# Second attention of a two-block network: two projections turned to feature-major, groups of heads placed inside the projection chunks, three bias tables built in an earlier layer

## The diff under test

The neighbourhood queries and keys (chunks 3 to 6) are multiplied feature-major: weights held still, activations streamed, again 48 matmuls of 256 columns a chunk. ACT and DVE write the sums straight into `q_t` and `k_t`; four of the seven `turn_heads` and four of the nine `copy` go. The groups' order becomes `NA_ORDER`: all four windowed groups first, then the four neighbourhood groups. Groups 0 to 3 stand inside chunks 4 to 8 on PE. All scores use one pair of banks (`SCORE_BANK`). Three of four `near_bias` move to rounds 5, 6 and 7 of `ffn1`, and `rpb_landed` is split in two for it; the fourth stands at the start of `na`. The last group's `mix` stands behind the first 12 matmuls of `project`.

```diff
+        NA_ORDER = ((0, 0), (0, 1), (1, 0), (1, 1), (0, 2), (0, 3), (1, 2), (1, 3))
...
-        def score_bank(st, n):
-
-            return 2 if st == "swa" or n >= 6 else 2 * (n % 2)
+        SCORE_BANK = 2
+        NEAR_BIASES_AT = {5: (1, 1), 6: (1, 0), 7: (0, 1)}
...
             def score(st, n):
...
+                    e.wait_ge(*qk_lo(st, f"q{g['g']}"))
+                    e.wait_ge(*qk_lo(st, f"k{max(g['g'] - 1, 0)}"))
+                    if n == 0:
+                        e.wait_ge(*copied(st, 0))
+                    else:
+                        e.wait_ge(*biased(st, n - 1))
...
+                def features(n, f):
+
+                    s, b = (NA + n) % SLOTS, QKV_BANKS["na"][n]
+                    if f == 0:
+                        open_chunk(n)
+                    hi, lo = w8(whi[s]), w8(wlo[s])
+                    out, cols = ps[:, b, f * T:(f + 1) * T], slice(f * P, (f + 1) * P)
+                    for k in range(KT):
+                        e.matmul(out, hi[:, k, cols], acthi[:, k, :], start=k == f == 0, stop=False, skip_group_check=True)
+                        e.matmul(out, hi[:, k, cols], actlo[:, k, :], start=False, stop=False, skip_group_check=True)
+                        last = e.matmul(out, lo[:, k, cols], acthi[:, k, :], start=False, stop=k == KT - 1, skip_group_check=True)
...
+                score("na", 4)
+                tokens(8, 1)
+                mix("na", 2)
+                turn_probs("na", 3)
+                score("na", 5)
+                mix("na", 3)
+                upper_rows(0, 0)
+                turn_probs("na", 4)
+                score("na", 6)
+                mix("na", 4)
+                upper_rows(0, 1)
+                turn_probs("na", 5)
+                score("na", 7)
+                mix("na", 5)
+                upper_rows(1, 0)
+                turn_probs("na", 6)
+                mix("na", 6)
+                upper_rows(1, 1).then_inc(*multiplied.up(NA + 9))
+                turn_probs("na", 7)
                 free.clear()
-                project("na", NA + 9, 5, lambda p: out_lo("na", 4 + p), True)
+                e.wait_ge(*out_lo("na", 5))
+                project("na", NA + 9, 5, lambda p: out_lo("na", 4 + p), True, lambda: mix("na", 7))
...
+                hi(c0 + 10)
+                exps(4)
                 copy(8)
...
+                mix(2)
+                turn(3)
+                exps(5)
+                mix(3)
                 hi(c0 + 11)
-                mix(N_GROUPS - 1)
+                turn(4)
+                exps(6)
+                mix(4)
+                turn(5)
+                exps(7)
+                mix(5)
+                turn(6)
+                mix(6)
+                turn(7)
+                mix(7)
...
+                    if st == "ffn1" and t in NEAR_BIASES_AT:
+                        near_bias(*NEAR_BIASES_AT[t])
...
+                normalise(3)
+                weigh(4)
+                rest(2)
                 lo(c0 + 10)
-                rest(N_GROUPS - 2)
+                normalise(4)
+                weigh(5)
+                rest(3)
+                normalise(5)
+                weigh(6)
+                rest(4)
+                normalise(6)
+                weigh(7)
+                rest(5)
                 lo(c0 + 11)
-                rest(N_GROUPS - 1)
+                normalise(7)
+                rest(6)
+                rest(7)
                 project("na", c0 + 9, 5)
```

More of the change, by code:

```diff
@@ L973, in na @@
                 first_token_chunks(4, NA)
[L974 to L990, removed]
+                free[QKV_BANKS["na"][2]] = copied("na", 0)
+                take(QKV_BANKS["na"][2])
@@ new lines, in na @@
+                turn_probs("na", 0)
+                score("na", 2)
+                features(6, 1)
+                mix("na", 0)
+                turn_probs("na", 1)
+                tokens(7, 0)
+                score("na", 3)
+                tokens(7, 1)
+                mix("na", 1)
+                turn_probs("na", 2)
+                tokens(8, 0)
+                score("na", 4)
[3 more added lines that the diff above has]
+                score("na", 5)
@@ L1469, in copy, with features @@
                     e.activation(qkv[:, :, first:first + WIDE], bank2(QKV_BANKS["na"][n]), ACT.Copy).then_inc(*copied.up("na", n))
[L1471 to L1474, removed]
+                def features(n):
+                    dest, first = (q_t, 4 + 2 * (n - 3)) if n < 5 else (k_t, 2 + 2 * (n - 5))
+                    e.wait_ge(*multiplied(c0 + n))
+                    e.activation(dest[0][:, first:first + 2, :], bank2(QKV_BANKS["na"][n]), ACT.Copy).then_inc(*qk_hi.up("na", NA_FEATURE_KEYS[n]))
@@ L1481, in na @@
-                turn_heads("na", "q3", 3, q_t, 6)
-                copy(6)
+                turn_heads("na", "q1", 6, q_t, 2)
+                features(4)
+                hi(c0 + 7)
+                exps(0)
+                exps(1)
+                features(5)
+                hi(c0 + 8)
+                turn(0)
+                exps(2)
+                features(6)
+                mix(0)
+                turn(1)
                 hi(c0 + 9)
-                turn_heads("na", "k1", 4, k_t, 2)
-                turn_heads("na", "k2", 5, k_t, 4)
@@ L1486, in na @@
-                exps(0)
+                exps(3)
                 copy(7)
-                exps(1)
-                turn(0)
+                mix(1)
+                turn(2)
+                hi(c0 + 10)
+                exps(4)
                 copy(8)
[L1491 to L1497, removed]
-                hi(c0 + 11)
@@ L2158, in na, with features @@
                 weigh, normalise, rest = attend("na")
[L2159 to L2164, removed]
+                def features(n):
+                    dest, first = (q_t, 4 + 2 * (n - 3)) if n < 5 else (k_t, 2 + 2 * (n - 5))
+                    turn_heads("na", NA_FEATURE_KEYS[n], QKV_BANKS["na"][n], dest, first)
+                lo(c0 + 2)
@@ L2173, in na @@
-                turn_heads("na", "k1", 4, k_t, 2)
-                turn_heads("na", "k2", 5, k_t, 4)
+                features(4)
+                lo(c0 + 7)
                 weigh(1)
                 normalise(0)
[L2177 to L2183, removed]
-                lo(c0 + 10)
```

153 lines of the change are left out of this document (93 added, 60 removed).

## The program it belongs to

```python
h = x @ w_in                       # 1024 -> 2304
qa, ka, va, qb, kb, vb = split(h)  # 512, 128, 128, 512, 512, 512 columns
oa = windowed_gqa_sink(rope(qa), rope(ka), va, sink)   # 8 query heads, 2 key heads
ob = neighborhood_attention(qb, kb, vb, rpb)           # 8 heads, 16-column window, bias table rpb
out = concat([oa, ob]) @ w_out     # 1024 -> 1024
x = layer_norm(alpha * x + out)
```

## Baseline

| | |
|---|---|
| median of 3 runs | 1285.94 us (1285.27 to 1287.49) |
| span of the profiled execution | 1285.8 us |
| PE busy (matmul) | 1257.6 us, 98% |
| DVE busy | 894.3 us, 70% |
| ACT busy | 710.5 us, 55% |
| stage `na` on PE | about 566 to 671 us of the span |

### Profiler output for the unedited kernel

The page is one execution under the profiler, slowest core; times in us unless marked ns, Lnnn a source line. Parts: engine busy times, 40 slices in busy tenths (PEclk is TensorE's granted clock), DMA queues, the critical chain, the costliest instruction groups (busy, mean ns, idle before and its releaser), DMA issues.

```text
span 1285.8 us, 19465 instructions
## 1 busy us (share of the span) xinstructions
PE 1257.6 (98%) x7940; PEld 1124.0 (87%) x7940; DVE 894.3 (70%) x1148; ACT 710.5 (55%) x909; POOL 161.8 (13%) x171
## 2 busy tenths in 40 slices
PE   9999999999999999999999999999999999999997
PEld 8889888888789888899888888889999989988886
DVE  6866656566866666567877566678899876866666
ACT  5446554455765555544854444447997873544442
POOL 0000000005804000010010000020326332100000
PEclk9999999999999999999999999999999989999999
DMA  8675666645249766666146555545444325655551
GB/s 278 204 229 176 208 196 190 191 152 189 67 115 215 222 186 187 190 182 214 47 158 235 196 196 196 187 143 162 138 159 133 131 99 191 203 196 197 196 190 39
DMA packets 214888, 224.52 MB, mean 175 GB/s; under 512 B 7312, under 2 KB 192016, under 8 KB 214672
## 3 DMA queue, kind: packets, MB, share of 16 engines
q1 hardware_dynamic: 211472, 213.41, 52.0%
q10 hardware_dynamic: 2304, 7.77, 1.8%
q0 software_dynamic: 1024, 2.10, 1.0%
HBM read 222.20 MB, written 1.05 MB: 174 GB/s over the span
## 4 chain that ended last, share of the span: by engine, by line
PE 85%; DVE 7%; ACT 3%; issue 1%; POOL 1%; DMA 1%; SPq 0%; DVEq 0%; ACTq 0%; POOLq 0%
PE ps L528 21%; PE ps L755 18%; PE ps L519 12%; PE ps L539 8%; PE ps L549 5%; PE ps L717 5%; PE ps L1115 3%; PE ps L511 3%; DVE wlo L1762 2%; PE ps L500 2%; PE ps L502 2%; PE ps L501 2%; ACT whi L1230 1%; DVE ssm_taps L2248 1%; PE ps L1096 1%
## 5 line engine op out<-in xcount | busy, mean ns | idle before, releaser
L1762 DVE TENSOR_TENSOR wlo<-raw,whi 128x2048 fp32r<-128x2048 f32 x199 | 456.4, 2299 | 125.6 <-ACT whi L1230 124.9
L1230 ACT ACTIVATE whi<-raw 128x2048 fp32r<-128x2048 f32 x202 | 385.2, 1909 | 87.0 <-PE ps L755 30.0
L528 PE MATMUL ps<-act,whi 128*128 128x512 f32 x1200 | 285.3, 390 | 0.4 <-DVE sum_sb L1905 0.4
L528 PEld LDWEIGHTS ps<-act,whi 128*128 128x128 f32 x1200 | 223.1, 188 | 45.7 <-DVE sum_sb L1905 0.7
L519 PEld LDWEIGHTS ps<-act,wlo 128*128 128x128 f32 x1416 | 180.8, 191 | 6.8 <-DVE wlo L1762 1.0
L519 PE MATMUL ps<-act,wlo 128*128 128x256 f32 x1416 | 184.0, 283 | 0.6 <-DVE wlo L1762 0.6
L1287 ACT ACTIVATE low_sb<-ps 128x512 f32<-128x512 f32 x88 | 52.4, 596 | 200.9 <-PE ps L519 200.9
L539 PE MATMUL ps<-whi,act 128*128 128x256 f32 x736 | 135.0, 287 | 1.1 <-DVE act L1843 1.1
L539 PEld LDWEIGHTS ps<-whi,act 128*128 128x128 f32 x736 | 114.8, 193 | 2.9 <-DVE act L1843 1.3
L1905 DVE TENSOR_TENSOR sum_sb<-ps,low_sb 128x512 f32<-128x512 f32 x88 | 60.4, 687 | 76.7 <-ACT low_sb L1287 76.7
L755 PE MATMUL ps<-whi,hidhi 128*128 128x512 f32 x336 | 104.2, 391 | 0.1
(11 more groups left out here) (238 smaller groups left out, 1858.6 us busy)
## 6 DMA issues: line engine op xcount, KB each, us to landing
raw<-in_mlp_w SPq DMA_DIRECT2D x128, 512.0 KB, 4.4
raw<-in_ffn_w_gate_up SPq DMA_DIRECT2D x88, 512.0 KB, 5.2
raw<-in_ssm_w_in SPq DMA_DIRECT2D x50, 512.0 KB, 4.8
raw<-in_ffn_w_down SPq DMA_DIRECT2D x44, 512.0 KB, 5.0
raw<-in_conv_w_in SPq DMA_DIRECT2D x24, 512.0 KB, 4.7
raw<-in_attn_w_in SPq DMA_DIRECT2D x18, 512.0 KB, 4.9
raw<-in_ssm_w_out SPq DMA_DIRECT2D x16, 512.0 KB, 4.3
raw<-in_attn_w_qkv SPq DMA_DIRECT2D x12, 512.0 KB, 4.4
```

What stands on the lines that cost most here:

```text
L528: e.matmul(bank2(b + f), hi[:, k, f * P:(f + 1) * P], act[:, :, k, :], start=k == 0, stop=False, skip_group_check=True)
L1230: e.activation(whi[s][:, :], raw[s][:, :], ACT.Copy).then_inc(*rounded.up(c))
L1762: e.tensor_tensor(wlo[s][:, :], raw[s][:, :], f32(whi[s][:, :]), ALU.subtract).then_inc(*split_by_vector.up(c))
```

## Measured

The kernel now needs 0.65% more time.

The changed kernel takes 1294.2 us (median of four runs, 1291.86 to 1296.11), the kernel before 1285.61 us; the ratio of the runs is 1.0065, with a 95% interval of 1.0051 to 1.008. Between the medians it is slower by 8.6 us. The forecast was 1295.5, with a range of 1290 to 1299.

What follows compares the result with a forecast made beforehand. PE was taken to bound the stage nearly everywhere, with DVE and ACT almost level from 626 to 646 us. Span 1285.8, plus 7.1 for the order and 2.5 for the clock, plus 0.1, gave 1295.5 us, range 1290 to 1299.

Steps and rivals of the forecast that it cites:

- What the change removes: Second attention: sixteen PE transposes go, 1.74 us; projections and moved bias builds count for nothing, biases at most 3.7 us.
- no difference: Projections on PE: still 48 matmuls of 256 columns a chunk with held and streamed sides exchanged, so no time change.
- The first step: Second attention: PE finishes score(4) at 627.35, so DVE's weigh(4) starts at about 627.4, with PE later than DVE.
- The second step: Late groups on DVE and ACT: one group follows another in 5.88 us, before 3.44, against 4.2 of PE work.
- the ring: Late groups' cycle of weigh, exps, mix, rest and normalise on DVE and ACT, nothing overlapping: 5.88 us, setting the pace.
- The third step: End of the late groups: with a copy and two weight remainders added, turn_probs(7) starts at 656.1, 8.2 us late.
- The two remainders: DVE's lo(NA+10) behind weigh(4) and lo(NA+11) ahead of normalise(7), 2.28 us each, added to the late groups' time.
- The fourth step: From turn_probs(7) to the MLP: PE idles 2.6 us for chunk NA+12; MLP starts at 678.0, stage 7.1 us longer.
- The fifth step: PE's clock: falls to half speed after idles of 4.7 us at mix(4) and 2.6 at chunk NA+12, costing 2.5 us.
- the term of 1.5 us: Slow clock behind PE's wait for chunk NA+12: 3.0 us at half speed lose 1.5 us of work.
- 7.1 + 2.5: Second attention's forecast loss: 7.1 us from the new order, net of removed PE work, plus 2.5 from clock falls.
- The frame of the sum: Whole kernel: the sum starts from the profile's span, 1285.8 us, plus 0.1 to reach the median of 1285.94.

Runs made afterwards that it cites:

- the last run: All four near_bias back in na, against the changed kernel with the late groups' ring opened and chunk NA+12 rounded ahead of mix(7): 1284.57 us, 0.9994 of before.

## Looking back

### Why the prediction was right, and where it was not

**What the change removes.** The 1.74 us of the transposes were right, and so was "no difference" for the projections: both by the run with the feature-major chunks alone. Nothing for the biases was right for the old order; in the new one they are worth some 0.5 us, as the last run says.

**The first step**, the start of `weigh(4)`: forecast 61.2 us behind the end of `ffn1` (627.4 - 566.18), measured 61.4 (624.31 - 562.94). It was put down to PE. In the trace the two engines are level there, as the prediction had it nearly: DVE ends `normalise(3)` at 624.24 and PE ends `score(4)` at 624.29.

**The second step**, the ring: forecast 5.88 us, measured 5.76, with the wait ahead of `rest` that ends with `mixhi`. That it is the ring and not the longest wait of PE was shown from both sides: with the ring opened the groups follow in 4.0 to 4.5 us, and with the longest wait shortened alone they still follow in 5.76.

**The third step**, its end: forecast 8.7 us from `weigh(4)` to `weigh(5)`, measured 8.45; `turn_probs(7)` forecast 89.9 us behind the end of `ffn1`, 90.9 with the slow clock, measured 90.7. The two remainders are paid there, as the run that moves them shows.

**The fourth step**: forecast a wait of 2.6 us for chunk NA+12, measured 2.33, with the chain over `mix(7)`, two DMA issues, `hi` and `lo` as it was written down. Taking it out alone leaves no other wait.

**The fifth step is the one that failed in part.** "I take a fall after both": the clock fell behind the wait at `mix(4)` and delayed `weigh(7)` by 1.14 us, where 1.0 was put; behind the wait for chunk NA+12 it did not fall in the profiled execution. In three of the runs above the same wait of 2.33 us was followed by 0.50. So the term of 1.5 us is not a constant but something that happens in some executions. It explains the stage: 7.1 + 2.5 were forecast, and 8.2 came, which is 7.1 and 1.1. That the 7.1 came to the tenth is partly luck: up to `turn_probs(7)` the forecast was 0.2 us too long, and from there to the MLP 0.4 too short (21.9 against 22.3). The scatter of the four runs goes with the clock too: the two at 1291.86 and 1292.52 have a granted clock of 0.996, the two at 1295.89 and 1296.11 of 0.993 and 0.992. Where it fell in those two is not on record.

**The frame of the sum** had a slip of its own: the span was taken as the execution's time. The profile after shows that some 1.8 us lie around it (1290.7 and 1292.52), so the profiled execution before took about 1287.6 us by its span, nearest to 1287.49, the slowest of its list, with the clock slow twice in the first attention. The total lost nothing by the slip, and that was luck: what the span leaves out and what this execution took above the median are about the same, so a base of 1285.9 was the median all the same. From the median, then, 9.6 us were forecast and 8.6 came (1285.61 to 1294.2). The total is as near as that although the terms of the clock hold only in some executions.

### What to carry to other kernels

When groups are laid into a pipeline, write down for each engine the order of one period and follow one group around it: if the step that frees the next group stands behind a wait for the one before, the engines take turns, whatever their busy shares say. Weighing one group ahead and letting the remainder come two groups later took no further buffer and shortened the stage by 6.8 us; with the last chunk rounded earlier as well, a loss of 8.2 us became a gain of 2.8. The longest wait in the list of the bounding engine need not be the place to mend: cutting it from 4.22 to 2.43 us left the time as it was, while exchanging two pairs of instructions on DVE, which was 69% busy, shortened the stage by 2.5 us.

### What the runs showed of the hardware

The clock's fall behind an idle stretch of PE is not settled by the length of that stretch. In the first attention, which the change does not touch, PE idles twice in each execution, for 2.8 and 2.2 us. Before, the clock was at 0.50 behind both the earlier trace rows; in the profile after it was at 1.00 behind both:

```profile
314.50:317.50 3.00, 3.00 (x31) 2.83 (x29) 2.13 (x2) 0.78 (x3) 2.94 (x2) 1.00 0.14 12
348.50:351.50 3.00, 3.00 (x23) 2.29 (x22) 2.90 (x14) 1.80 (x9) 2.81 (x4) 1.00 0.03 7
```

The end of `ffn1` tells how often it fell ahead of it: at 562.9 us with none, at 564.3 to 564.6 in the three profiles with one fall, at 566.0 to 566.2 in the six with two. So one fall costs some 1.6 us of PE work, and the two alone move a whole execution by 3.2. Behind a wait of 2.4 us at `mix(4)` the clock fell in one run and not in another, and behind one of 4.22 us it stayed slow twice as long in one as in another. What decides it can't be seen in these traces. For a comparison of a fraction of a per cent it means: compare the stage, and take many executions for the whole.
